# The first projection of a hybrid decoder layer by quarters of w_ada and pieces of h, with inverse roots from token rows

## The edit

w_ada's two thirds come in four quarters, each with the columns of shift and scale for 256 rows of h, as two transfers of 1 MB; VectorE adds six of the eight row groups and TensorE takes the other two itself. h of block 0 is built quarter by quarter, and TensorE projects four token tiles at once in four PSUM banks, one piece of h after the other, in every block. The squares of block 0 go to TensorE without GpSimd. The inverse roots of blocks 1 to 3 come from a second copy of x, by token rows (`x_rows`, 2 MB each, in the room that w_ada leaves): ScalarE squares and sums each row, VectorE puts the roots on diagonals, and a matmul with ones spreads them into a bank from which VectorE reads them. The two engines that make h's high part change for block 0: ScalarE writes it with a second activation.

```diff
     XK = KT // 4
-    BUILT_BESIDE = [(0,), (1, 2), (3,)]
-    SQUARED_BESIDE = [(0,), (1, 2), (3,), ()]
+    QUARTERS = 4
+    BY_VECTOR = KT - 2
+    ROOT_STEPS = 6
     par_landed = sem("par_landed")
...
+            for half in range(2):
+                ks = slice(half * 4, (half + 1) * 4)
+                sp.dma_start(ada_land[:, quarter, ks, :], a["w_ada"][quarter, :, ks, :]).then_inc(ada_landed[2 * quarter + half], 16)
+        def load_rows_of_x(b):
+            sp.wait_ge(ada_done, b)
+            sp.dma_start(x_rows[:, b - 1, :, :], a["x_rows"][b - 1]).then_inc(ada_landed[2 * (b - 1)], 16)
+        load_x(0)
+        load_x(1)
         for name, dst in (("cols", cols), ("const", const), ("fcols", fcols), ("resets", resets), ("w_gates", wg_land)):
             sp.dma_start(dst[tuple(slice(None) for _ in dst.shape)], a[name]).then_inc(par_landed, 16)
-        for k in range(KT):
-            sp.dma_start(ada_land[:, k, :], a["w_ada"][k]).then_inc(ada_landed[k], 16)
-            if k < 4:
-                load_x(k)
-        for n in range(KT):
-            load_w(n)
-        for q in range(4, PIECES):
-            load_x(q)
+        load_x(2)
+        load_x(3)
+        for quarter in range(QUARTERS):
+            load_ada(quarter)
+            load_w(2 * quarter)
+            load_w(2 * quarter + 1)
+            if quarter == 1:
+                load_x(4)
+        for b, qs in ((1, (5, 6)), (2, (7, 8)), (3, range(9, PIECES))):
+            load_rows_of_x(b)
+            for q in qs:
+                load_x(q)
...
     def _(pool):
-        def add_squares(q):
-            for i in range(XK):
-                at = q * XK + i
-                b, k = divmod(at, KT)
-                pool.wait_ge(squared, at + 1)
-                if k == 0:
-                    if b:
-                        pool.wait_ge(sums_done, b)
-                    pool.tensor_copy(acc[:, :], sq[:, at % 2, :]).then_inc(summed, 1)
-                else:
-                    pool.wait_ge(summed, at)
-                    pool.tensor_tensor(out=acc[:, :], in0=acc[:, :], in1=sq[:, at % 2, :], op=ALU.add).then_inc(summed, 1)
         def clear_columns():
...
-        for q in range(4):
-            add_squares(q)
         for n in range(KT):
...
@@ -620,25 +618,81 @@
     @block.tensor
     def _(pe):
-        def sums(b):
-            pe.wait_ge(summed, KT * (b + 1))
-            if b:
-                pe.wait_ge(rstd_log, b)
-            pe.matmul(ps[:, BANK_SUMS, :], ones, acc[:, :], start=True, stop=True).then_inc(sums_done, 1)
-        def gates(b):
-            pe.wait_ge(h_done, 4 * (b + 1))
-            pe.wait_ge(wg_step, 5)
-            if GATE_BANK[b] == BANK_SUMS:
-                pe.wait_ge(rstd_log, TB)
+        def first_sums():
+            for k in range(KT):
+                pe.wait_ge(squared, k + 1)
+                ins = pe.matmul(ps[:, BANK_SUMS, :], ones, sq[:, k % 2, :], start=(k == 0), stop=(k == KT - 1))
+                ins.then_inc(squares_read if k < KT - 1 else sums_done, 1)
+        def spread_roots(b):
+            pe.wait_ge(roots_ready, b)
+            if b == 1:
+                pe.wait_ge(rstd_log, 1)
+            else:
+                pe.wait_ge(normalized, 4 * b)
+            pe.matmul(ps[:, BANK_SUMS, :], ones, roots[:, :, :].rearrange("p t n -> p (t n)"), start=True, stop=True
+                      ).then_inc(sums_done, 1)
+        def ada_tile(quarter, at, k):
+            return ada_land[:, quarter, k, at * P:(at + 1) * P]
+        def ada_rows(quarter):
+            pe.wait_ge(ada_landed[2 * quarter + 1], 16)
+            if quarter >= 2:
+                pe.wait_ge(mod_step, 2 * (quarter - 1))
+            for at in range(4):
+                for k in range(BY_VECTOR, KT):
+                    pe.matmul(ps[:, ADA_BANK + quarter % 2, at:at + 1], ada_tile(quarter, at, k), cols[:, C_C + k:C_C + k + 1],
+                              start=(at == 0 and k == BY_VECTOR), stop=False)
+        def ada_columns(quarter):
+            pe.wait_ge(ada_added, BY_VECTOR * (quarter + 1))
+            for at in range(4):
+                ins = pe.matmul(ps[:, ADA_BANK + quarter % 2, at:at + 1], ada_tile(quarter, at, 0), ones[:, 0:1], start=False, stop=(at == 3))
+            ins.then_inc(ada_done, 1)
+        def gates_piece(b, j):
+            if j == 0 and GATE_BANK[b] == BANK_SUMS:
+                pe.wait_ge(normalized, PIECES)
+            if b == 0 and j == 0:
+                pe.wait_ge(wg_step, 5)
             block_cols = slice(b * NB, (b + 1) * NB)
-            for k in range(KT):
+            for k in (2 * j, 2 * j + 1):
                 for part in range(2):
                     ins = pe.matmul(ps[0:GATE_ROWS, GATE_BANK[b], :], wg[:, k, :], tokens(part, k, block_cols),
                                     start=(k == 0 and part == 0), stop=(k == KT - 1 and part == 1))
-            ins.then_inc(gates_psum, 1)
+            if j == 3:
+                ins.then_inc(gates_psum, 1)
+        def project_block(b):
+            for j in range(4):
+                if b == 0 and j + 1 < QUARTERS:
+                    ada_rows(j + 1)
+                    ada_columns(j + 1)
+                pe.wait_ge(h_done, 4 * b + j + 1)
+                for t in range(4 * b, 4 * (b + 1)):
+                    if j == 0 and b:
+                        pe.wait_ge(taken_by["scalar"], taken_count(t - 4))
+                    for k in (2 * j, 2 * j + 1):
+                        if t == 0:
+                            wait_low(pe, k)
+                        for x, w in ((0, 0), (0, 1), (1, 0)):
+                            ins = pe.matmul(ps[:, bank_of(t), :], tokens(x, k, slice(t * P, (t + 1) * P)), ring[ring_slot(k)][:, w, :],
+                                            start=(k == 0 and x == 0 and w == 0), stop=(k == KT - 1 and x == 1))
+                    if j == 3:
+                        ins.then_inc(unit_done, 1)
+                gates_piece(b, j)
+                if b + 1 < TB and j == (1 if b else 2):
+                    spread_roots(b + 1)
...
-        for half in range(2):
-            pe.wait_ge(ada_added, KT + half)
-            for s in range(2):
...
+        for n in range(TT, len(UNITS)):
             project(n)
-            if (kind, i) == ("group", MV):
-                b, j = divmod(part, 4)
-                if b + 1 < TB and j == (1 if b == 0 else 0):
...
@@ -844,29 +879,44 @@
     @block.scalar
     def _(act):
         def square(q):
-            act.wait_ge(x_landed[q % X_RING], (q // X_RING + 1) * 16)
+            act.wait_ge(x_landed[q], 16)
             for i in range(XK):
                 at = q * XK + i
                 if at >= 2:
-                    act.wait_ge(summed, at - 1)
-                act.activation(sq[:, at % 2, :], xb[:, q % X_RING, i, :], ACT.Square).then_inc(squared, 1)
-        def inverse_root(b):
-            act.wait_ge(sums_done, b + 1)
-            if b:
-                act.wait_ge(normalized, 4 * b)
+                    act.wait_ge(squares_read, at - 1)
+                act.activation(sq[:, at % 2, :], xb[:, q, i, :], ACT.Square).then_inc(squared, 1)
+        def first_inverse_root():
+            act.wait_ge(sums_done, 1)
             act.activation(rt[:, :], ps[:, BANK_SUMS, :], ACT.Ln, bias=eps[:, 0:1], scale=1.0 / D_MODEL).then_inc(rstd_log, 1)
-            act.wait_ge(rstd_log, b + 1)
+            act.wait_ge(rstd_log, 1)
             act.activation(rt[:, :], rt[:, :], ACT.Exp, scale=-0.5).then_inc(rstd_ready, 1)
+        def inverse_roots(b):
+            act.wait_ge(ada_landed[2 * (b - 1)], 32)
+            first = (b - 1) * ROOT_STEPS
+            for t in range(4):
+                row = x_rows[:, b - 1, t, :]
+                act.activation(row, row, ACT.Square, accum_out=small[:, 4 * (b - 1) + t:4 * (b - 1) + t + 1]).then_inc(tok_step, 1)
+            four = small[:, 4 * (b - 1):4 * b]
+            act.wait_ge(tok_step, first + 4)
+            act.activation(four, four, ACT.Ln, bias=eps[:, 0:1], scale=1.0 / D_MODEL).then_inc(tok_step, 1)
+            act.wait_ge(tok_step, first + 5)
+            act.activation(four, four, ACT.Exp, scale=-0.5).then_inc(tok_step, 1)
         def modulate(q):
             act.wait_ge(normalized, q + 1)
-            act.wait_ge(mod_step, 2 if q % 4 < 2 else 4)
+            act.wait_ge(mod_step, 2 * (q % 4 + 1))
             for i in range(XK):
                 k = q % 4 * XK + i
                 x = xb[:, q % X_RING, i, :]
+                if q < 4:
+                    ins = act.activation(tokens(0, k, slice(0, NB)), x, ACT.Identity, bias=shift[:, k:k + 1], scale=gain[:, k:k + 1])
+                    if i == XK - 1:
+                        ins.then_inc(h_high, 1)
                 act.activation(x, x, ACT.Identity, bias=shift[:, k:k + 1], scale=gain[:, k:k + 1]).then_inc(modulated, 1)
...
             square(q)
-        for n in range(3):
-            weights(n)
-        inverse_root(0)
-        weights(3)
-        for q in range(4):
```

(180 more changed lines are left out.)

49 lines of the change are left out of this document (21 added, 28 removed).

## The program it belongs to

```python
shift, scale, gate = jnp.split(c @ w_ada + b_ada, 3, axis=-1)
h = rms_norm(x, norm_g) * (1.0 + scale) + shift          # x (2048, 1024)
u = h @ w_in                                             # split into
#   mLSTM q, k (causal conv4 + SiLU), v, o, z, i, f   (4 heads x 128)
#   FoX   q, k (per-head RMS norm), v, z, f           (8 heads x 64)
h_m = mlstm_chunkwise(mq, mk, mv, ig, lf)
y_m = head_layer_norm(sigmoid(m_o) * h_m, mlstm_norm_g) * silu(m_z)
y_f = forgetting_attention(fq, fk, fv, logf) * silu(f_z)
x = x + gate * (jnp.concatenate([y_m, y_f], -1) @ w_out)
```

## Baseline

| what | value |
| --- | --- |
| median of 3 runs (lowest, highest) | 746.93 us (742.98, 748.1) |
| the profiled execution, its own time | 741.4 us |
| its span, core by core | 731.4 to 739.1 us (the page shows a core of 737.5) |
| granted TensorE clock, core by core | 0.976 to 0.985 |
| PE busy / DVE / ACT / POOL | 86% / 58% / 42% / 37% |
| PE busy tenths in the first five of 40 slices (18.4 us each) | 0, 1, 3, 7, 9 |
| ScalarE square of x, 128x512, mean of 32 | 623 ns |
| VectorE inverse root times x, 128x1024, mean of 16 | 1532 ns |
| sum of squares, 128x512 fp32 matmul, mean of 8 | 855 ns |
| HBM read / written | 76.96 / 19.04 MB |

### Profiler output for the unedited kernel

How to read it: one execution, slowest core, us unless ns; L and a number is a source line. 1 busy time by engine, 2 the same in 40 slices (tenths; PEclk the granted TensorE clock), 3 DMA queues, 4 the chain that set the end, 5 groups by cost and what they waited for, 6 DMA issues and landing times.

```text
span 737.5 us, 9226 instructions; the slowest of 8 cores (731.4 to 739.1 us)
## 1 busy us (share of the span) xinstructions
PE 635.7 (86%) x3298; PEld 521.9 (71%) x3298; DVE 424.8 (58%) x748; ACT 306.3 (42%) x576; POOL 273.1 (37%) x263
## 2 busy tenths in 40 slices
PE   0137979899995999898999999999997898989795
PEld 0034748678784788896888887878896687878684
DVE  2686546354687886765341034575365678777524
ACT  1135454412323224454231134453355676677720
POOL 1448265212341111443132145574563434243520
PEclk9999999999997999999999999999999899999998
DMA  8953144355242212566224186674636341513401
GB/s 243 331 159 115 58 129 103 111 160 182 66 135 100 72 52 79 153 174 189 72 85 129 44 174 197 120 186 112 158 138 228 124 171 58 179 51 144 163 38 57
DMA packets 33872, 96.59 MB, mean 131 GB/s; under 512 B 4547, under 2 KB 5955, under 8 KB 30756
## 3 DMA queue, kind: packets, MB, share of 16 engines
q1 hardware_dynamic: 28036, 77.63, 35.3%
q0 software_dynamic: 5792, 18.39, 7.4%
HBM read 76.96 MB, written 19.04 MB: 130 GB/s over the span
## 4 chain that ended last, share of the span: by engine, by line
PE 48%; DVE 21%; DMA 11%; ACT 8%; issue 5%; POOL 4%; SPq 2%; ACTq 0%; DVEq 0%; POOLq 0%
PE ps L666 27%; DVE conv L1254 5%; DMA land<-in_w_groups 4%; PE ps L1783 4%; DMA land<-in_w_tiles 3%; PE ps L1763 3%; PE ps L1833 3%; PE ps L1798 2%; DVE conv L1250 2%; PE ps L639 2%; PE ps L678 2%; POOL ring L385 2%; DVE xb L1196 2%; PE ps L747 2%; DMA xb<-in_xT 1%
## 5 line engine op out<-in xcount | busy, mean ns | idle before, releaser
L666 PE MATMUL ps<-ring,h_first 128*128 128x512 f32 x480 | 122.4, 409 | 18.4 <-issue 8.1
L666 PEld LDWEIGHTS ps<-ring,h_first 128*128 128x128 f32 x480 | 92.1, 194 | 44.9 <-DVE h_first L1204 10.6
L666 PE MATMUL ps<-ring,h_second 128*128 128x512 f32 x480 | 117.0, 397 | 0.0
L666 PEld LDWEIGHTS ps<-ring,h_second 128*128 128x128 f32 x480 | 89.1, 188 | 20.6
L678 PE MATMUL ps<-h_second,ring 128*128 128x256 f32 (+2 forms) x528 | 83.5, 316 | 1.4 <-POOL ring L385 1.3
L678 PEld LDWEIGHTS ps<-h_second,ring 128*128 128x128 f32 x528 | 73.9, 190 | 8.8 <-issue 1.5
L1887 DVE TENSOR_TENSOR probs<-ps,probs 128x512 fp32r<-128x512 f32 x64 | 44.1, 690 | 44.2 <-ACT probs L1994 43.7
L385 POOL TENSOR_TENSOR ring<-land,ring 128x512 fp32r<-128x512 f32 x39 | 55.0, 1420 | 34.2 <-ACT ring L883 34.1
L900 ACT ACTIVATE stag<-ps 128x512 f32<-128x512 f32 x32 | 19.0, 593 | 92.3 <-PE ps L666 90.7
L1994 ACT ACTIVATE probs<-ps 128x512 fp32r<-128x512 f32 x64 | 37.9, 594 | 41.7 <-PE ps L1763 41.6
L1254 DVE SCALAR_TENSOR_TENSOR conv<-ubuf,kept,conv 128x512 f32<-128x512 f32 (+1 forms) x60 | 50.5, 841 | 2.1
(11 more groups left out here) (236 smaller groups left out, 1269.5 us busy)
## 6 DMA issues: line engine op xcount, KB each, us to landing
land<-in_w_tiles SPq DMA_DIRECT2D x48, 256.0 KB, 3.7
ada_land<-in_w_ada SPq DMA_DIRECT2D x8, 1024.0 KB, 21.7
xb<-in_xT SPq DMA_DIRECT2D x16, 512.0 KB, 4.6
land<-in_w_groups SPq DMA_DIRECT2D x32, 256.0 KB, 4.0
pair<-scratch_g SPq DMA_DIRECT2D x8, 1024.0 KB, 6.4
scratch_v_m<-stag POOLq DMA_DIRECT2D x16, 256.0 KB, 3.0
xb<-in_w_ada_gate SPq DMA_DIRECT2D x8, 512.0 KB, 6.7
scratch_k_m<-ubuf POOLq DMA_DIRECT2D x16, 256.0 KB, 2.7
```

Of the source, the lines that this page charges most:

```text
L666: ins = pe.matmul(bank, tokens(x, k, tok), piece[:, w, :], start=(k == 0 and x == 0 and w == 0), stop=(k == KT - 1 and x == 1))
```

## On the chip

Change in run time: -3.0%.

The changed kernel takes 723.56 us (median of 4 runs, from 720.66), the kernel before 745.73 us beside it: a ratio of 0.9702, 95% interval 0.9638 to 0.9766. A second series gave 725.63 us against 746.82 us, 0.9726 (0.9692 to 0.9760). The profiled execution took 725.07 us; its cores' spans are 705.3 to 723.3 us. The forecast was 724 us.

A forecast was written before the change was run, and what follows sets the result against it. TensorE was taken to set the pace from about 57 us, waiting for data and modulation before. Values ending 25 us sooner, less 2 us for bunched evictions and gates, gave 747 - 23 = 724 us, between 712 and 739.

The forecast's parts named there:

- TensorE idles for data at the start: Before the first projection at 56.70 us, TensorE waits for data and modulation; from about 57 us on it sets the pace.
- a block costs 26.3 us of TensorE before and after: Value projection: 24 matmuls per tile take 5.6 us, a block's gates 3.85 us, so little TensorE work is removed.
- what moves is the start: Block 0's projection begins with the first quarters of w_ada; the values then end 25 us sooner, at 153 us.
- Token rows were forecast to land near 54 us: Loads at the start: the 15.7 MB up to the first token rows arrive near 54 us at 323 GB/s.
- Block 0 was to end near 70 us: First three pieces of four tiles done before the last low part, near 63 us, so block 0 ends near 70 us.
- Stalls at block changes: Between value blocks: 4 us in all, for stores of values and the inverse roots of blocks 2 and 3.
- The values were to end at 153 us: End of the value projection: block 0, three more blocks of 26.3 us and 4 us of stalls, giving 153 us.
- The lead of 25 us: At the end of the values: 153 us, 25 us sooner than before, a lead that passes to the keys.
- The 2 us taken off for what bunches at the end of block 3: End of block 3: evictions and gates that now bunch there take 2 us off the lead.
- The way in which it could have ended slower: ScalarE's in-order waits for token rows and value stores stall every block some 12 us: about 758 us; chance of slower 0.04.

## Review

### Why the prediction was right in its number and incomplete in its cause

**The main cause.** The projection of block 0 starts at 33.6 us instead of 56.7 us and runs beside the loads of w_ada, so block 0 is over at 71.0 us instead of 90.9 us (medians of the cores). The new route of squares and roots then lets blocks 1 to 3 follow with 4.2 us of idling on TensorE. Each part was taken away by itself: with all sums of w_ada put ahead of the projection the kernel took 733.66 us, with blocks 1 to 3 put back to squares through GpSimd and tile after tile 735.51 us, against 723.56 us for the whole change and 745.73 us before. By the ratios the first lost 10 and the second 12 of the 21 to 22 us.

**That TensorE idles for data at the start, and that this is where the time lies:** right. The keys, the first units behind the values, start 23.4 us sooner (19.7 us in a second series) and the kernel is 22 us (21 us) faster, so what follows changed the lead by no more than 1.5 us.

**The overlap with w_ada is about half of it.** The forecast began block 0 with the first quarters of w_ada and held that a block costs 26.3 us of TensorE before and after. In the kernel before, block 0 took 34.2 us: its first tile took h piece by piece, with waits and with six matmuls in up to 2.93 us, where 1.66 us are full speed. With all sums of w_ada put ahead, the changed kernel still started block 0 at 53.0 us, did it in 27.7 us and was over with it 10.2 us sooner than the kernel before. How this part divides among four tiles at once, the sums of w_ada by quarters and the order of the loads was not tested.

**The step that was incomplete: "what moves is the start".** Between the two kernels it is nearly so: 18.0 to 19.9 us of the lead are there when block 0 is over, and blocks 1 to 3 take 86.8 us instead of 88.9 us. But the forecast charged the new route of squares and roots as a cost only, and didn't ask whether the old one could serve an early block 0. With block 0 early and the old route and tile order kept, block 0 was over at 68.8 us, 22.1 us sooner than before, and the keys started only 8.4 us sooner. GpSimd added the squares of block 1 at 1.5 us each until 71.2 us, TensorE stood still for 6.6 us, and then ran at half clock between waits for each piece of h. Blocks 1 to 3 took 101.5 us that way, 86.8 us with the change (medians of each core's own time). With the new roots and only the tile order put back they took 90.1 us and the kernel 726.42 us, so some 11 of these 15 us are the route of squares and roots. ScalarE's order probably had a share in it: it squared the rest of block 1 only behind block 0's modulation, and GpSimd had nothing to add for 3.6 us. The number came out right because the sum used the new route's times throughout; taken as it stands it would give the version with the old route some 724 us too, where 735.51 us were measured.

**Terms of the sum.** Token rows were forecast to land near 54 us and landed between 53.7 and 60.0 us, by core, with a median of 55.8 us. Block 0 was to end near 70 us: its last projection matmul ended at 71.0 us. Stalls at block changes were to be 4 us: 4.2 us of idling in blocks 1 to 3, all of it for stores of values and none for the roots in the slowest core. The values were to end at 153 us: 156.8 us. The missing 4 us are the 1 us of block 0 and the last gates behind it (0.9 us), two matmuls that spread the roots (1.02 us each, not in the sum), and 12 matmuls behind the wait for stores, which took 4.61 us instead of 2.96 us in most cores; these are together somewhat more than 4 us, as a block's matmuls took a little less than 26.3 us.

**Two errors that cancel.** The lead of 25 us was counted from 178.2 us, the end of the values in one core of the kernel before; the median of its cores is 180.2 us. So the values ended 3.8 us later than forecast, but the lead fell short by 1.6 us only. The 2 us taken off for what bunches at the end of block 3 were about 1 us: a lead of 23.4 us at the keys became 22.2 us in the time, and the first key's convolution starts 7.7 us after the key matmuls instead of 6.8 us (7.2 us in the second series), since the last store of values holds the staging room. That the forecast came within half a microsecond is in part luck.

**A term that wasn't there: the clock.** Pieces of 24 matmuls took 7.1 to 8.6 us in block 0 where they were slow, and 5.8 us are full speed; the granted clock was 0.50 in parts of this stretch. Between the first three pieces TensorE waited 0.5 us or less. Ahead of the last piece it waited 0.4 to 2.2 us in all eight cores for h, whose modulation stood behind the token rows in ScalarE's order, so in that run the slow pieces hardly moved the end of block 0. In the second series three of eight cores didn't wait there, and in them the slow pieces cost time; how much was not measured.

**The way in which it could have ended slower,** ScalarE's in-order waits for token rows, is there but small. Putting the row roots behind block 0's modulation changed nothing (725.35 us, beside 725.63 us for the changed kernel in the same series). Leaving the rows out altogether gave 718.44 us, by the ratios 6 us less, with an interval from nothing to 13 us. The wait for value stores at the start of block 1, 3.9 us in the slowest core, seems partly of their making: without the rows it is 1.8 us in the same core of another run.

### What to carry to other kernels

When a long load is followed by a product, split the load by what the first rows of the product need, and keep several output tiles open in PSUM, so that each piece is used for all of them as it comes. Then look at the next thing that the earlier start will meet: here the old route of later blocks, squares through GpSimd and tile after tile, took back 14 of the 22 us at the keys. And a lead at a mark such as "block 0 is over" isn't a gain yet; read the next mark too.

### What the runs showed of the hardware

In these runs waits cost half clock on top of themselves. With the old squares kept, four groups of six matmuls, the first behind 6.6 us of waiting and the others behind 1.0 to 2.8 us, ran at a granted clock of 0.50 for 16 us, 2.9 us a group instead of 1.66 us.

The recorded clock isn't to be trusted at the start of this kernel. The kernel before shows 1.00 in a window in which six matmuls took 2.90 us, as many as at the recorded 0.50 above. Window of core 5 of the kernel before, its first projection matmuls (length, busy time of PE, PEld, DVE, ACT, POOL, then PEclk, DMA share, GB/s):

```profile
56.70:59.60 2.90, 2.90 (x6) 1.81 (x6) 2.87 (x2) 2.90 (x6) 2.36 (x2) 1.00 0.58 160
```

So the fall of the mean clock from 0.983 to 0.966 (medians of the cores) doesn't show by itself that the change lost anything; the durations of the matmuls have to be compared.

The cores of one run differ by up to 10 us in when the keys start (152.2 to 162.5 us) though all do the same. Their token rows land up to 6 us apart, and the three cores where they land last (58.1 to 60.0 us) are the three whose keys start last (162.1 to 162.5 us).
